# The triangular inversion keeps both the inverse and its transpose by matmuls, instead of turning one into the other on VectorE

**Profile.** One profiled execution on the slowest core, in us unless ns is written; L12 is line 12 of the kernel. 1 busy time (PEld: TensorE's weight loads), 2 busy tenths in 40 slices (PEclk: granted clock), 3 DMA queues, 4 the chain that ended last, 5 costly groups with the idle time before them and its releaser, 6 DMA issues. The chain is left out here.

```text
span 2494.0 us, 39409 instructions
## 1 busy us (share of the span) xinstructions
PE 2193.4 (88%) x16401; PEld 1105.2 (44%) x16401; DVE 1020.0 (41%) x1928; ACT 463.0 (19%) x911; POOL 230.1 (9%) x181
## 2 busy tenths in 40 slices
PE   6989988879998998887898977968969889999998
PEld 3543436634463343653444433545634454444442
DVE  1057786532126767743223551486321331111112
ACT  1020441120102143111222331422110200000000
POOL 0021400000020320000004530500000000000000
PEclk9999998989998999998998988979989889999999
DMA  4235010021315301002202101111023569999997
GB/s 154 68 128 187 9 47 24 20 85 34 113 45 186 135 5 43 24 19 93 70 17 68 34 26 55 47 32 40 20 77 117 221 249 405 422 422 422 422 422 299
DMA packets 62652, 330.88 MB, mean 133 GB/s; under 512 B 7200, under 2 KB 9760, under 8 KB 33696
## 3 DMA queue, kind: packets, MB, share of 16 engines
q1 hardware_dynamic: 62496, 328.64, 34.2%
HBM read 322.06 MB, written 5.77 MB: 131 GB/s over the span
## 5 line engine op out<-in xcount | busy, mean ns | idle before, releaser
L422 PE MATMUL ps<-store,side_ring 128*128 128x512 f32 x784 | 400.5, 634 | 16.2 <-DMA side_ring<-in_w_rwkv 6.2
L2408 PE MATMUL ps<-expert_ring,xe 128*64 128x512 f32 x1024 | 224.9, 597 | 2.8 <-DVE back L2517 1.7
L422 PEld LDWEIGHTS ps<-store,side_ring 128*128 128x128 f32 x784 | 137.4, 196 | 172.5 <-issue 148.8
L335 PE MATMUL ps<-store,side_ring 128*128 128x512 f32 x384 | 170.2, 606 | 1.9 <-DVE store L301 1.9
L2408 PEld LDWEIGHTS ps<-expert_ring,xe 128*64 128x64 f32 x1024 | 73.4, 138 | 150.9 <-issue 148.7
L422 PE MATMUL ps<-store 128*128 128x512 f32 x224 | 118.3, 662 | 19.0 <-DMA store<-in_w_merge 18.5
L335 PEld LDWEIGHTS ps<-store,side_ring 128*128 128x128 f32 x384 | 74.7, 195 | 96.3 <-issue 94.2
L2436 PE MATMUL ps<-expert_ring,store 128*64 128x512 f32 x512 | 113.1, 600 | 1.4 <-DVE store L2493 1.4
L1493 PE MATMUL ps<-store,weight_ring 128*128 128x512 f32 x256 | 110.7, 593 | 1.9 <-DVE store L301 1.9
L2465 ACT ACTIVATE store<-ps 128x1024 f32<-128x1024 f32 x16 | 16.4, 1024 | 419.5 <-PE ps L2408 419.5
L2480 DVE SCALAR_TENSOR_TENSOR x<-ps,mod,x 128x512 f32<-128x512 f32 x64 | 48.1, 751 | 108.1 <-PE ps L2385 103.7
(11 more groups left out here) (418 smaller groups left out, 3449.7 us busy)
## 6 DMA issues: line engine op xcount, KB each, us to landing
expert_ring<-in_w_expert SPq DMA_DIRECT2D x192, 1024.0 KB, 16.4
mixed<-in_w_ada SPq DMA_DIRECT2D x24, 1024.0 KB, 5.0
side_ring<-in_w_attn SPq DMA_DIRECT2D x32, 512.0 KB, 3.8
side_ring<-in_w_rwkv SPq DMA_DIRECT2D x20, 512.0 KB, 4.3
weight_ring<-in_ple_gate SPq DMA_DIRECT2D x16, 512.0 KB, 3.7
store<-in_w_merge SPq DMA_DIRECT2D x14, 512.0 KB, 4.0
side_ring<-in_w_conv SPq DMA_DIRECT2D x12, 512.0 KB, 3.6
chosen<-in_w_o SPq DMA_DIRECT2D x8, 512.0 KB, 5.5
```

What stands on the lines that cost most here:

```text
L335: last = nc.tensor.matmul(ps[:, u, :], ring[:, u, k, :], src[:, k, :], start=(k == 0), stop=(k == kt - 1))
L422: ins = self.nc.tensor.matmul(self.ps[:, self.banks[j % banks], :], self.ring[:, j % self.slots, k, :], self.src[:, k, :], start=(k == 0), ...
L2408: last = nc.tensor.matmul(ps[w, 2 * ep + half, :], xe[:, ep, k, :], ring[:, unit % SLOTS, k2, S * half:S * half + S], start=(k == 0), stop ...
```

**Old kernel.**

| | before |
|---|---|
| median of 3 runs, us | 2495.76 (2495.18 to 2497.25) |
| the profiled execution: its own time, span, us | 2495.76, 2494.0 |
| busy share: PE, PEld, DVE, ACT, POOL | 88%, 44%, 41%, 19%, 9% |
| mean granted TensorE clock | 0.936 |
| inversion, first layer: first DVE transpose starts, last side matmul ends | 413.14, 461.89 us |
| inversion, second block: first DVE transpose starts, last side matmul ends | 1622.81, 1737.21 us |
| first copy of a second product (L1018) starts, first layer and second block | 422.33, 1645.0 us |
| side matmul records (L422), first layer and second block | 40, 64 |
| granted clock, 1621 to 1645 us and 1645 to 1720 us | 0.55, 0.96 |
| granted clock, 408 to 422 us and 422 to 462 us | 0.76, 1.00 |

**Reference program.**

```python
L = jnp.where(strict, jnp.einsum('bhncd,bhnsd->bhncs', kb, k) * decay, 0.0)
T = lax.linalg.triangular_solve(eye + L, jnp.broadcast_to(eye, L.shape), left_side=True, lower=True,
                                unit_diagonal=True)
u = T @ vb
w = T @ (kb * jnp.exp(gc)[..., None])
```

**Patch.** A third product, placed straight (rows and columns of the same half), makes the next `inv` directly, so that both `inv` and `inv_t` are kept by masked copies out of PSUM; the transposes are gone from the loop. The first product and the product for `inv_t` are now placed across (from the low half of the rows to the high half of the columns and back) for all blocks, where before half of the blocks were placed straight and half across. At the start TensorE transposes `lower` by matmuls with the identity, and DMAs copy `lower` from each half of the partitions into the other half of `inv`, where VectorE then writes all but the first-level entries from the identity. PSUM banks 2 to 7 are used, one for each product and parity of the job. The last level makes no `inv`.

```diff
--- before.py
+++ after.py
@@ -918,68 +918,81 @@
 
 
     ps = M.ps
-    blocks, mid = gsize, gsize // 2
+    blocks = gsize
     level = M.c("level").rearrange("p (l d t) -> p l d t", l=6, d=3)
 
-    def mask(lv):
-
-        return level[:, lv, 1:1 + dirs, :].bitcast(U32).unsqueeze(2).broadcast_to([P, 2, mid, CH])
+    def mask(lv, flip):
+
+        m = level[:, lv, flip:flip + dirs, :].bitcast(U32)
+        if dirs == 1:
+            return m.broadcast_to([P, blocks, CH])
+        return m.unsqueeze(2).broadcast_to([P, dirs, blocks // dirs, CH])
+
+    rest = M.c("not_first").bitcast(U32).unsqueeze(1).broadcast_to([P, blocks, CH])
 
     def view(ap):
 
-        return ap.rearrange("p (d b) t -> p d b t", d=2)
-
-    def flat(ap):
-
-        return ap.rearrange("p b t -> p (b t)")
-
-    def made_in(first):
-
-        return ps[:, first:first + 2, 0:mid * CH].rearrange("p d (b t) -> p d b t", b=mid)
-
-    def place(bank, b, rows):
-
-        return ps[rows, bank, (b % mid) * CH:(b % mid + 1) * CH]
+        return ap if dirs == 1 else ap.rearrange("p (d b) t -> p d b t", d=dirs)
+
+    def bank(i):
+        return ps[:, i, 0:blocks * CH].rearrange("p (b t) -> p b t", b=blocks)
 
     with ExitStack() as stack:
         sb = lambda name, shape: buffer(nc, stack, name, shape)
         half = sb("half", [P, 2, blocks, CH])
         eye = M.c("ident2").unsqueeze(1).broadcast_to([P, blocks, CH])
-        with phase(nc, eyes=0, t_ready=0, inv_ready=0, half_copied=0, made=0, product_used=0, dve=0,
+        with phase(nc, moved=groups, eyes=0, lt_ready=0, t_ready=0, inv_ready=0, half_copied=0, made=0, product_used=0, dve=0,
                    **side.SEMAPHORES) as (block, s):
             side.attach(s)
-            jobs = 5 * groups
-            steps = jobs + 2
+            steps = 5 * groups + 2
             portion = lambda step: side.products * step // steps
-            low_rows, high_rows = (0, slice(0, HD)), (HD, slice(HD, P))
-            straight = ((low_rows, low_rows), (high_rows, high_rows))
-            across = ((low_rows, high_rows), (high_rows, low_rows))
-            places = [(b, n, pair) for i in range(mid) for b, n, pairs in ((i, 0, straight), (mid + i, 1, across)) for pair in pairs]
+
+            halves = ((0, slice(0, HD)), (HD, slice(HD, P)))
+            here_there = (halves, halves[::-1])
 
             @block.sync
             def _(sp):
+                for g in range(groups):
+                    for (_, here), (_, there) in zip(*here_there):
+                        sp.dma_start(inv[there, g], lower[here, g]).then_inc(s["moved"][g], 16)
                 side.load(sp)
+                for g in range(groups):
+                    sp.wait_ge(s["moved"][g], 32)
 
             @block.tensor
             def _(pe):
                 def mm(out, lhs, rhs, row, col):
                     return nc.tensor.matmul(out, lhs, rhs, start=True, stop=True, tile_position=(row, col))
 
+                for g in range(groups):
+                    if g >= 2:
+                        pe.wait_ge(s["t_ready"], g - 1)
+                    for b in range(blocks):
+                        for row, here in halves:
+                            last = mm(bank(4 + g % 2)[here, b, :], lower[here, g, b, :], M.c("ident2")[here, :], row, row)
+                    last.then_inc(s["lt_ready"], 1)
                 for job in range(steps):
                     g, k, old, og = job % groups, job % 2, job - 2, (job - 2) % groups
-                    if job < jobs:
+                    if job < 5 * groups:
                         pe.wait_ge(s["t_ready"], job + 1)
                     if old >= 0:
                         pe.wait_ge(s["half_copied"], old + 1)
-                    if job < jobs:
-                        for b, n, ((row, here), (col, there)) in places:
-                            last = mm(place(2 + 2 * k + n, b, there), lower[here, g, b, :], inv_t[here, g, b, :], row, col)
-                    if old >= 0:
-                        pe.wait_ge(s["inv_ready"], 3 * (old + 1))
-                        if old >= 1:
-                            pe.wait_ge(s["product_used"], old)
-                        for b, n, ((row, here), (col, there)) in places:
-                            last = mm(place(6 + n, b, here), inv[there, og, b, :], half[there, old % 2, b, :], col, row)
+                    if old == 0:
+                        pe.wait_ge(s["t_ready"], groups)
+                    if 0 <= old < groups:
+                        pe.wait_ge(s["inv_ready"], old + 1)
+                    if old >= 2:
+                        pe.wait_ge(s["product_used"], old - 1)
+                    for b in range(blocks):
+                        if job < 5 * groups:
+                            for (row, here), (col, there) in zip(*here_there):
+                                last = mm(bank(2 + k)[there, b, :], lower[here, g, b, :], inv_t[here, g, b, :], row, col)
+                        if 0 <= old < 4 * groups:
+                            for row, here in halves:
+                                mm(bank(4 + k)[here, b, :], half[here, k, b, :], inv[here, og, b, :], row, row)
+                        if old >= 0:
+                            for (row, here), (col, there) in zip(*here_there):
+                                last = mm(bank(6 + k)[there, b, :], inv[here, og, b, :], half[here, k, b, :], row, col)
                     last.then_inc(s["made"], 1)
                     side.multiply(pe, portion(job + 1))
 
@@ -987,9 +1000,10 @@
             def _(act):
                 for g in range(groups):
                     nc.scalar.activation(inv_t[:, g], eye, ACT.Copy).then_inc(s["eyes"], 1)
-                for job in range(jobs):
+                for job in range(5 * groups):
                     act.wait_ge(s["made"], job + 1)
-                    nc.scalar.activation(view(half[:, job % 2]), made_in(2 + 2 * (job % 2)), ACT.Copy).then_inc(s["half_copied"], 1)
+                    nc.scalar.activation(half[:, job % 2], bank(2 + job % 2), ACT.Copy,
+                                         ).then_inc(s["half_copied"], 1)
                     if taker == "scalar":
                         side.take(act, portion(job) // side.kt)
                 if taker == "scalar":
@@ -998,28 +1012,23 @@
             @block.vector
             def _(dve):
                 own = Own(dve, s["dve"])
-
-                def turn(g):
-
-                    nc.vector.transpose(flat(inv[:, g, 0:mid]), flat(inv_t[:, g, 0:mid])).then_inc(s["inv_ready"], 1)
-                    for (_, here), (_, there) in across:
-                        nc.vector.transpose(flat(inv[there, g, mid:blocks]), flat(inv_t[here, g, mid:blocks])).then_inc(s["inv_ready"], 1)
-
                 for g in range(groups):
-                    own.step(nc.vector.transpose(flat(inv[:, g]), flat(lower[:, g])))
                     dve.wait_ge(s["eyes"], g + 1)
-                    nc.vector.copy_predicated(view(inv_t[:, g]), mask(0), view(inv[:, g])).then_inc(s["t_ready"], 1)
+                    dve.wait_ge(s["lt_ready"], g + 1)
+                    own.step(nc.vector.copy_predicated(view(inv_t[:, g]), mask(0, 1), view(bank(4 + g % 2))))
+                    dve.sem_inc(s["t_ready"], 1)
                 for g in range(groups):
-                    dve.wait_ge(s["t_ready"], g + 1)
-                    turn(g)
-                for job in range(jobs):
+                    dve.wait_ge(s["moved"][g], 32)
+                    nc.vector.copy_predicated(inv[:, g], rest, eye).then_inc(s["inv_ready"], 1)
+                for job in range(5 * groups):
                     lv, g = 1 + job // groups, job % groups
                     dve.wait_ge(s["made"], job + 3)
-                    own.step(nc.vector.copy_predicated(view(inv_t[:, g]), mask(lv), made_in(6)))
+                    k = job % 2
+                    if lv < 5:
+                        own.mark(nc.vector.copy_predicated(view(inv[:, g]), mask(lv, 0), view(bank(4 + k))))
+                    own.step(nc.vector.copy_predicated(view(inv_t[:, g]), mask(lv, 1), view(bank(6 + k))))
                     dve.sem_inc(s["product_used"], 1)
                     dve.sem_inc(s["t_ready"], 1)
-                    if lv < 5:
-                        turn(g)
                     if taker == "vector":
                         side.take(dve, portion(job) // side.kt)
                 if taker == "vector":
```

**Predicted.** It took TensorE to bound the inversions: second block 120 us against 114, each first-block layer 55.5 against 49.5, together +16 to +18, lowered to +14 for overlap. Forecast 2510 us, range 2488 to 2524.

**Effect.** Slower: a run takes 1.9% more time than it did.

The changed kernel takes 2543.62 us (2540.29 to 2543.96), the kernel before 2495.47 us in the same comparison: ratio 1.0186, interval 1.0174 to 1.0200.

The account below looks back on a forecast made before the run.

Parts of the forecast that it names:

- That VectorE would stop being the limit and TensorE take over: In the inversions, VectorE's work per job falls to about 1.75 us (second block) and 1.5 (first); TensorE gets a third product.
- two products in the same two quadrants of the array: In the inversion loops, first and third product lie in the two off-diagonal quadrants: 32 matmuls at 0.058, 1.86 us at most.
- The outcome that the forecast weighed against its own: Inversions: products overlap at 0.46 us each, second block saves 10, first breaks even, kernel 2484 us; faster by over 0.2%: 0.19.
- That the straight product hides beside them: In the second block's steps, the straight product runs hidden beside the two off-diagonal ones, within the 1.75 us for products.
- The size of a step: TensorE: 1.75 us of products plus 1.2 per side matmul with drain in the second block; 1.3 plus 1.2 in the first.
- That the DMA copies would cost little: At the inversions' start, copies of the lower triangle have the whole start-up to land and cost little; lateness only adds.
- The start-up: Before the second block's loop: shrinks from some 22 us to about 10, partly at half clock; first block, 4 us.
- The 2 to 4 us taken off for better overlap: Over all three inversions: part of the +16 to +18 us may be hidden by better overlap, so +14 was forecast.
- its own sum of 16 to 18 us: Three inversions together: +6 us in the second block and +6 twice in the first, given as +16 to +18.

**Why the direction was right and the size was wrong.**

The forecast was 14 us slower, 2510 us with a range of 2488 to 2524; measured were 48 us more, 2543.62. Two products in the same quadrants are the main cause of the loss. What the forecast missed are 14 us of waits behind the DMA copies and 14 us in the length of the steps.

**That VectorE would stop being the limit and TensorE take over: right.** The forecast had VectorE's work for a job in the second block fall to 1.75 us. It fell to 1.35 us of copies, and TensorE's step sets the pace. Jobs with a side matmul follow every 3.07 us instead of 2.4, and every 2.60 instead of 2.05 in the first block.

**The main cause: two products in the same two quadrants of the array.** The forecast said that the first product and the one for `inv_t` would no longer spread, and priced them by the load of the two quadrants they share. This was right in kind, and it carries the largest part of the loss. The kernel before spread each product over all four 64x64 quadrants, and 16 matmuls took 0.46 us; the change puts these two products across for all blocks, so a pair of quadrants gets 16 pairs of matmuls a step at 0.117 us a pair, 1.87 us. With the kernel before altered in this alone, still two products and transposes, the kernel took 2523.9 us: 30 us slower, its loops 34 us longer, of the 37 that the whole change adds to them. With the changed kernel's products all in one pair of quadrants, the count unchanged, it took 2589.1 us, with steps of 4.00 us (24 x 0.117 = 2.8, and 1.2 for the side matmul). The outcome that the forecast weighed against its own, all products at 0.46 us as if spread and 2484 us (its terms give 2486), did not come for this reason.

**That the straight product hides beside them: right.** On the last level of the changed kernel, which has no straight product, a job took the same 3.07 us. A step is set by where its matmuls stand and not by their number.

**The size of a step: too small, and one of two steps that failed.** The sum took 1.75 us for the products, though its own rate of 0.058 a matmul gave 1.86, and 1.87 was measured. In the first block it took 2.5 for a step with a side matmul, and 2.60 was measured. In the second block 28 full steps with a side matmul cost 3.4 us more than reckoned (0.12 each), and nine without one took 22.1 us where 9 x 1.75 = 15.8 was reckoned. In four of the nine TensorE paused for 0.5 to 1.5 us, 3.8 in all; the cause stays open, but neither the kernel before nor the two kernels with the altered placement had such pauses in their loops. That is 10 us in the second block and 2 in each layer, 14 in all.

**That the DMA copies would cost little: wrong, and the other step that failed.** It put the copies at nothing. They do land before TensorE needs them. What was overlooked is who stands behind them: SyncE issues them ahead of the side projection's first weights, 16 copies take it 12.4 us, and TensorE, which issues in order, waited 4.5, 4.9 and 4.9 us for weights, 14 in all. So the start-up (to VectorE's first copy of a product) was 13.4 and 13.8 us in the layers, where it had been 9.2, and 21.7 in the second block, where it had been 22.2. In the second block the first steps behind the wait also ran at half clock: a side matmul took 2.07 us there, 1.12 later. With the side loads issued first the kernel took 2528.5 us. The start-ups gave back 10 us of the 14 and the loops took 1.4 of that, because the copies then come late themselves; in the second block, where the wait was gone, the clock stayed full and the start-up took 16.4 us. The rest of the difference is in stretches that no edit touches. What the kernel would take without the copies, no run shows.

**The start-up: right, but set against the wrong number.** The forecast let it shrink from some 22 us to about 10 in the second block. The 22 hold TensorE's first three steps, which the forecast counts again in its 110 us of steps; the 10 can only be the preparation. This took 9.4 us up to TensorE's first step, and 3.1 in each layer where 4 was taken, 2 us less in all. So the sum leaves nothing out, but a saving of 12 us was never in it.

**The 2 to 4 us taken off for better overlap: without ground.** A step that TensorE fills completely has nothing left to overlap. With it the forecast lay below its own sum of 16 to 18 us (three times 6 is 18).

**The sum.** 14 forecast, 4 taken off, 14 for the steps, 14 for the waits on weights, 2 less for the preparation, and 3 outside the inversions make 47 of the 48 us.

A kernel with the third product and balanced quadrants, which this account says should be faster than the changed one, was not tried. By the rates measured (an estimate) its products would take 12 x 0.117 = 1.40 us a job in the second block, and a step with a side matmul 2.60, still over the 2.40 of the kernel before; it could gain only on steps without one and on the preparation. The kernel before keeps straight and across matmuls in different PSUM banks, and the change fills six banks with three products in two parities; whether the two placements could share a bank, no run shows.

**What to carry to other kernels.**

When small matmuls are packed into the array, count them for each quadrant and not in all: the fullest quadrant set the step here (0.117 us for each 64x64x64 float32 matmul in it), and a product in emptier ones added nothing to it. When work is taken from the limiting engine, lay out the next engine's step at its measured rate before counting a gain, and round it up, not down. A DMA that has time to land can still cost time: look at what is queued behind it on the issuing engine, and which in-order engine waits for that.

**What the hardware showed that was not expected.**

- Issuing a copy between SBUF halves took SyncE 0.78 us (16 in 12.42 us, 64 partitions of 2 KB each; 8 in 6.05 us at 1.5 KB). The Trainium skill, DMA: Bandwidth & Descriptors, section Issuing engines are not separate DMA queues, calls the sequencer's time for starting a DMA usually small beside the DMA itself. For one copy the trace agrees (0.78 us to issue, a median of 2.4 us to landing); for sixteen in a row the measured 12.4 us decide, and 4.9 us of waiting on TensorE came behind them. Issuing from another engine was not tried.
- Quadrants that share their rows do not hold each other up: 16 matmuls took 0.46 us over all four quadrants and 0.93 over two, and a pair straight with two pairs across took no longer than the two pairs across, 0.234 us.
- TensorE paused for up to 1.5 us in the middle of a step, four times in 113 us, with nothing in the profile that it waited for, when three products shared the quadrants two to one (48 matmuls in 1.87 us). With the same 48 in 2.8 us it did not.
- Untouched stages with the same instructions differed by up to 6 us between executions (750.6 and 756.7 us behind the last inversion; 558.4 and 563.1 between the first two). In the first pair the clock was at half for 58 and 72 us; in the second for about as long in both, 72 and 68. A difference of a few us is better read from the stage that was changed than from the whole time.
